# A common stage of projections and decay streams: small pieces of work move ahead of each unit's wait, and their sums move to three banks

## The chip, the core and the metric

The kernel runs on one core of a Trainium2 chip. The metric is the device time of one execution in microseconds; lower is better. The engines are named as the profile names them: PE is TensorE (PEld its weight loads), DVE is VectorE, ACT is ScalarE, POOL is GpSimd, SP is SyncE, which here only issues DMAs. Each engine works through its own instructions in program order and waits on semaphores that other engines or DMAs raise.

## What is computed

Two layers of a diffusion backbone over 1024 latent and 256 context tokens, 1024 wide, in float32. Layer 0 projects the normalised tokens, runs a dense attention and a bidirectional RWKV-7 time mixing side by side, gates both and projects back. Layer 1 does the same with a windowed attention. The change is in layer 0's first stage, which computes the projection and, from part of it, the streams that the time mixing scans:

```python
hx = _rms(x, g_pre) * (1 + sc_x) + sh_x
bx = (hx @ w_in)[..., rwkv columns]                       # 1792 of 3584 columns
p = p + mu * (0.5 * (pp[:, :-2] + pp[:, 2:]) - p)         # mix with both neighbours
r, k, v, zw, za = split(p)
decay = exp(-exp(-softplus(-(w0 + tanh(zw) @ w2)) - 0.5)) # per direction
a = sigmoid(a0 + za @ a2)                                 # per direction
kk = k * k_k / max(norm(k * k_k), 1e-12)
kmod = k * (1 + (a - 1) * k_a)
return r, decay, kk, kk * a, kmod, v
```

## The kernel before

The program is a chain of stages with a barrier between two of them: `projected` (name "in"), `chunked_scan`, `attention`, `closing`, then `projected`, `attention`, `closing` again for layer 1. The change touches only `projected`, and there mostly what only layer 0's call runs (its argument `decay`).

**Units.** The projection is cut into 28 jobs of 128 output columns, and each job into three units: tokens 0-511, 512-1023 and the 256 context tokens. These 84 units are numbered 0 to 83. For a unit PE runs 8 x 3 products (`split_products`, L164: the high and low halves of operands) into one of three accumulators `acc`. The jobs have kinds. A *mix* job (14 of them, for r, k, v and z) is copied to `pad` by ACT, mixed with its neighbours by POOL and DVE (`neighbours`, `mix_job`), and stored to `rkvz`. A *rope* job (queries and keys) is normalised and rotated, and stored. A *value* job is turned and stored. A *gate* job gets a SiLU on ACT and DVE, and is stored. The list `jobs0` sets the order: 2 gate jobs, 1 key job, 1 value job, 4 query jobs, 14 mix jobs, 6 gate jobs.

**Iterations.** All engines walk through one list `order`: first the ten turns of the input ("T"), between them the first units, then ("U", i) for i up to 87. In iteration i PE multiplies unit i, ACT reads unit i-1 (`read`), DVE gates unit i-1 or splits the next job's weights (`split`) or mixes a job whose last unit is i-2, and POOL stores what is ready. So an engine's iteration contains a wait for the unit's product.

**Items and slots.** From unit 40 on the same iterations carry the streams. There are 60 items: for each of four pairs of heads five N items (norm of the keys of 256 tokens) and then ten X items (256 tokens in one direction d). A slot t of an engine holds that engine's pieces of the items around t; `slots(what, i)` says which slots stand in iteration i, and the table `slot_of_unit` gives one slot a unit for the first five and then 27 slots for 20 units. The slots stand at the *end* of each engine's iteration. Slot 0 waits for the z blocks, which `load_z` brings in after POOL's `clear` (iteration 36) has found all heads stored, because the streams' buffers lie where the ropes' buffers were.

An X item goes through the engines like this. PE: two products of 64 rows, `in_aux<-in_tz,in_w2s` (L1142) and `in_aux<-in_za,in_a2s` (L1143), one in the lower and one in the upper half of the array, into two banks of `aux` out of four. ACT, `rates`: tanh and an affine step to `rate`, tanh to `sigs`. DVE, `sums`: a scan to `cum` (L961) and a subtraction to `before` (L963). ACT, `exponentials`: exp(-cum) to `e_to` (L617), exp of `before` (L618), exp(+cum) (L620), and a copy of chunk totals. DVE, `products`: b_, km (L979, an affine step of `sigs`), km times k, and four products into `streams_out` (L986 to L993). POOL, `store_streams`. The last X item of two has a bonus on DVE (L999, L1001) and a turn of V on PE (L1150), which ACT reads (`values_out`). An N item: ACT squares the keys (L585), PE sums the squares (L1132), DVE clamps (L938), ACT takes the reciprocal root and half its square (L592, L594), DVE refines and scales (L944, L946, L950). The sums of squares and V's turns share the single bank `side`.

In one slot t, an engine's pieces belong to items t and t-1:

```python
if item(t)[0] == "X":                # PE
    loras(*item(t)[1:])
if item(t - 1)[0] == "X":            # ACT
    exponentials(*item(t - 1)[1:])
if item(t)[0] == "X":
    rates(*item(t)[1:])
if item(t)[0] == "X":                # DVE
    sums(*item(t)[1:])
if item(t - 1)[0] == "X":
    products(*item(t - 1)[1:])
```

## Time and profile before

| what | value |
|---|---|
| time of the runs, median of 3 | 2562.45 us (2557.42 to 2573.48) |
| time of the profiled execution | 2570.19 us |
| span of its trace, first to last instruction | 2568.4 us |
| mean granted TensorE clock | 0.913 |
| PE busy / DVE / ACT / POOL | 2136.6 / 1292.0 / 905.7 / 723.5 us |

The profiled execution is 1.8 us longer than its span and 7.7 us longer than the median of the runs. Busy time of PE counts matmuls whose ends are modelled, so a busy PE is not PE at its peak. Stage "in" of layer 0 runs from the start to about 657 us; the page's mean over the span says little of it, so the rows below are taken from its stretches.

### The profile page before, as it was taken

To read this page: it belongs to the slowest core of one execution; us is meant where nothing else is said; L and a number is where in the kernel's file an instruction comes from. 1 tells how busy PE (TensorE), PEld (TensorE's weight loads), DVE (VectorE), ACT (ScalarE), POOL (GpSimd) and SP (SyncE) were. 2 spreads that over 40 slices of the span, in tenths; PEclk is the share of its full clock that TensorE was granted. 3 is DMA by queue.
4 is the path that set the end of the run, shared out by engine and by line. 5 is a ranking of instruction groups with operands and counts; after the bars stand their busy time and mean duration, and the time that the engine had idled before them with its cause. 6 is when DMAs were issued, how large, how long until landed. Compare 5 with 4: busy or idle time off the path is not lost. (4 is left out here: it accounts for less than half of the span.)

```text
span 2568.4 us, 61120 instructions
## 1 busy us (share of the span) xinstructions
PE 2136.6 (83%) x26174; PEld 1797.4 (70%) x26174; DVE 1292.0 (50%) x2064; ACT 905.7 (35%) x1765; POOL 723.5 (28%) x786
## 2 busy tenths in 40 slices
PE   3899998787268888887699994993999969999988
PEld 1667876565267777777488884773777758888866
DVE  4335467886344545444354444965636424444422
ACT  2223144465345455553133332223334202333311
POOL 2256322211123232332050001443457315000012
PEclk6999998898589999999799996996999968999989
DMA  8556444553321121210331105534434353111162
GB/s 299 179 144 159 129 143 155 187 182 116 125 90 54 61 70 55 76 53 17 83 107 33 34 21 192 182 110 159 119 103 113 103 129 107 50 53 50 37 202 90
DMA packets 207052, 280.70 MB, mean 109 GB/s; under 512 B 39641, under 2 KB 145017, under 8 KB 205761
## 3 DMA queue, kind: packets, MB, share of 16 engines
q1 hardware_dynamic: 168736, 171.52, 22.1%
q0 software_dynamic: 25680, 81.58, 10.0%
q10 hardware_dynamic: 12368, 23.70, 3.1%
q8 instruction: 209, 3.42, 0.5%
q14 instruction: 59, 0.48, 0.1%
HBM read 188.78 MB, written 87.95 MB: 108 GB/s over the span
## 5 line engine op out<-in xcount | busy, mean ns | idle before, releaser
L164 PE MATMUL in_acc<-in_hi,in_whi 128*128 128x512 f32 (+1 forms) x1024 | 400.6, 391 | 19.6 <-DVE in_lo L840 17.6
L164 PE MATMUL in_acc<-in_lo,in_whi 128*128 128x512 f32 (+1 forms) x1024 | 379.6, 371 | 0.0
L164 PE MATMUL in_acc<-in_hi,in_wlo 128*128 128x512 f32 (+1 forms) x1024 | 379.5, 371 | 0.0
L164 PEld LDWEIGHTS in_acc<-in_hi,in_whi 128*128 128x128 f32 x1024 | 199.3, 195 | 72.3 <-issue 42.2
L164 PEld LDWEIGHTS in_acc<-in_lo,in_whi 128*128 128x128 f32 x1024 | 199.3, 195 | 35.1 <-issue 5.3
L164 PEld LDWEIGHTS in_acc<-in_hi,in_wlo 128*128 128x128 f32 x1024 | 198.6, 194 | 33.1
L1937 DVE TENSOR_REDUCE window_top<-window_score 128x1 f32<-128x640 f32 (+1 forms) x128 | 101.3, 791 | 194.9 <-PE window_score L2020 194.9
L1937 DVE TENSOR_REDUCE dense_top<-dense_score 128x1 f32<-128x640 f32 (+1 forms) x144 | 112.4, 780 | 163.0 <-PE dense_score L2024 163.0
L2062 PEld LDWEIGHTS dense_outs<-dense_V,dense_p 128*128 128x128 f32 x1344 | 169.5, 191 | 8.5 <-ACT dense_p L1905 5.0
L2062 PE MATMUL dense_outs<-dense_V,dense_p 128*128 128x65 f32 x1344 | 169.9, 269 | 0.9 <-ACT dense_p L1905 0.8
L2062 PE MATMUL window_outs<-window_V,window_p 128*128 128x65 f32 x1216 | 164.9, 281 | 1.5 <-ACT window_p L1905 1.1
L2062 PEld LDWEIGHTS window_outs<-window_V,window_p 128*128 128x128 f32 x1216 | 157.6, 200 | 8.7 <-ACT window_p L1905 2.6
L1458 DVE TENSOR_TENSOR scan_X<-scan_X,scan_small 128x512 f32<-128x512 f32 x80 | 55.0, 688 | 173.3 <-PE scan_small L1586 172.2
L1591 PE MATMUL scan_wide<-scan_XT,scan_Y 64*64 64x64 f32 x3200 | 121.9, 225 | 23.2 <-issue 23.1
L2236 POOL MEMSET close_eps<- 128x1 f32 x2 | 0.2, 104 | 481.1 <-POOLq L127 481.1
L1905 ACT ACTIVATE dense_p<-dense_turned 128x512 f32<-128x512 f32 x168 | 96.2, 597 | 107.8 <-PE dense_turned L2048 107.2
L164 PE MATMUL close_acc<-w_hi,close_hi 128*128 128x512 f32 x288 | 117.6, 408 | 18.2 <-DVE close_lo L2310 18.2
L1324 POOL TENSOR_TENSOR scan_DG<-scan_LB,scan_lmask 128x512 f32<-128x512 f32 x20 | 25.4, 1268 | 362.0 <-ACT scan_LB L1371 362.0
L1591 PEld LDWEIGHTS scan_wide<-scan_XT,scan_Y 64*64 64x64 f32 x3200 | 107.8, 137 | 23.5 <-issue 23.5
L1567 PE MATMUL scan_small<-scan_X,scan_off 64*64 64x64 f32 x3200 | 117.8, 225 | 7.5 <-issue 6.6
L1333 POOL TENSOR_TENSOR scan_off<-scan_LA,scan_lmask 128x512 f32<-128x512 f32 x100 | 124.1, 1277 | 0.0
L1567 PEld LDWEIGHTS scan_small<-scan_X,scan_off 64*64 64x64 f32 x3200 | 107.9, 140 | 13.7 <-issue 12.8
(269 smaller groups left out, 5163.8 us busy)
## 6 DMA issues: line engine op xcount, KB each, us to landing
streams<-in_streams_out POOLq DMA_DIRECT2D x40, 512.0 KB, 3.8
scan_L<-streams SPq DMA_DIRECT2D x80, 256.0 KB, 3.6
in_wl<-in_w_mod ACTq DMA_DIRECT2D x32, 512.0 KB, 4.3
in_raw<-in_w_in_even SPq DMA_DIRECT2D x28, 512.0 KB, 4.5
in_raw<-in_w_in_odd SPq DMA_DIRECT2D x20, 512.0 KB, 3.8
close_ga<-gates SPq DMA_DIRECT2D x18, 512.0 KB, 4.0
in_wm<-in_w_mod SPq DMA_DIRECT2D x8, 1024.0 KB, 12.4
gates<-in_outs POOLq DMA_DIRECT2D x32, 256.0 KB, 3.6
```

The lines of the kernel that those rows point to most:

```text
L164: last = pe.matmul(out, a(k), b(k), start=(k == 0 and x == 0), stop=(k == n - 1 and x == 2))
L1324: pool.tensor_tensor(DG[:], LB[:], lmask[:, 0:1, :].to_broadcast([P, NU, HD]), ALU.mult).then_inc(diagonal, 1)
L1333: pool.tensor_tensor(off[s][:, k], triangles, lmask[:, k + 1:k + 2, :].to_broadcast([P, NU, HD]), ALU.mult).then_inc(off_done, 1)
L1458: dve.tensor_tensor(X[s][:], X[s][:], small[s][:], ALU.subtract).then_inc(x_less[s], 1)
L1567: return pe.matmul(small[s][half_of(1 - c), u, :], off[s][half_of(c), k, u, :], X[s][half_of(c), u, :], start=True, stop=True)
L1591: return pe.matmul(wide[s][half_of(1 - c), u, :], Y[s][half_of(1 - c), u, :], XT[j % 3][half_of(1 - c), u, :], start=True, stop=True)
L1905: act.activation(p[:, s % NP_], turned[s % NTURN][:], ACT.Exp, scale=SCALE).then_inc(expd, 1)
L1937: dve.tensor_reduce(top[:, i % NSLOT, x, r:r + 1], score[:, :, 0:width], AXS, ALU.max).then_inc(topped, 1)
L2062: last = pe.matmul(outs[i % 2][:, r * HW:(r + 1) * HW], p[:, s % NP_, r * P:(r + 1) * P], v, start=(k == 0 and r == 0), stop=(k == n - 1 a ...
L2236: pool.memset(eps[:, 0:1], EPS).then_inc(readied, 1)
```

## The change

- **Order of the jobs.** Five mix jobs (both z blocks and the first pair's k, r, v) come first, then key, value and queries, then the other nine mix jobs, then all eight gate jobs. Before, two gate jobs came first and the fourteen mix jobs stood together.
- **Place of the slots.** In each engine's iteration the slots now stand *ahead* of what waits for the unit. They begin with unit 38, 63 slots are spread evenly over units 38 to 84, and none is left for iterations 85 to 87.
- **Distance between the pieces of an item.** They are spread over more slots: PE's products for X at slot t-3, ACT's `rates` at t-1, DVE's `sums` at t, ACT's `exponentials` at t+1, DVE's `products` and POOL's store at t+2. For N: square at t-2, sum of squares at t-1, clamp at t+1, root at t+2, unit keys at t+3.
- **Banks.** An X item's two small products go into the two halves of one bank, `aux[:, n % 3]`, three items deep; both use the same 64 rows of the array. The fourth bank of `aux` and `side` take turns for sums of squares and turned values. `ksq` and `sigs` get three buffers, `km` two per direction.
- **Work.** The subtraction to `before` on DVE and its exp on ACT go: `falls` holds exp(-cum) with a border of ones, and is read at two offsets. DVE's affine step to `km` moves to ACT. `load_z` issues two DMAs fewer, POOL clears `falls` once.

```diff
-    CLEAR_AT, N_AT = 36, 40
+    CLEAR_AT, N_AT, FLUSH = 36, 38, 3
-        slot_of_unit[u] = min(len(items) + 1, max(0, min(u - N_AT, NSG) + max(0, (u - N_AT - NSG) * 27 // 20)))
+        slot_of_unit[u] = min(len(items) + FLUSH, max(0, u - N_AT) * (len(items) + FLUSH) // (NU + 1 - N_AT))
...
+            two = (aux[:, 3], side)
...
                 def rates(b, s, d):
+                    act.wait_ge(lora_a, n + 1)
-                        act.wait_ge(subtracted, n - 1)
+                        act.wait_ge(summed_r, n - 1)
-                    act.activation(sigs[:, h], aux[:, 2 + h, 0:SG], ACT.Tanh, scale=0.5, bias=a0h[:, d, b:b + 1]).then_inc(sig_done, 1)
+                    act.activation(sigs[:, n % 3], aux[:, n % 3, SG:2 * SG], ACT.Tanh, scale=0.5, bias=a0h[:, d, b:b + 1]).then_inc(sig_done, 1)
+                    act.activation(km[:, q % 2, d], sigs[:, n % 3], ACT.Identity, scale=kac[:, b:b + 1], bias=kan[:, b:b + 1]).then_inc(mixed_k, 1)
...
                 def exponentials(b, s, d):
-                    act.activation(e_to[:], cum[:, h], ACT.Exp, scale=-DECAY).then_inc(exp_to, 1)
-                    act.activation(before[:, h], before[:, h], ACT.Exp, scale=-DECAY).then_inc(exp_in, 1)
+                    act.activation(falls[:, d, :, 1 - d:CHUNK + 1 - d], cum[:, h].rearrange("p (c n) -> p c n", n=CHUNK), ACT.Exp,
+                                   scale=-DECAY).then_inc(exp_to, 1)
...
                 def slot(t):
...
+                    if item(t + 1)[0] == "X":
+                        rates(*item(t + 1)[1:])
+                    if item(t - 2)[0] == "N":
+                        root_keys(*item(t - 2)[1:])
+                    if item(t + 2)[0] == "N":
+                        square_keys(*item(t + 2)[1:])
+                    if item(t - 3)[0] == "X" and item(t - 3)[3] == 1:
+                        values_out(*item(t - 3)[1:3])
...
+                    for t in slots(what, i):
+                        slot(t)
                     if 0 <= i - 1 < NU:
                         read(i - 1)
...
-                    for t in slots(what, i):
-                        slot(t)
...
                 def sums(b, s, d):
-                    dve.tensor_tensor(before[:, h], cum[:, h], rate[:, h], ALU.subtract).then_inc(subtracted, 1)
...
                 def products(b, s, d):
-                    dve.tensor_scalar(km[:, d], sigs[:, h], kac[:, b:b + 1], kan[:, b:b + 1], ALU.mult, ALU.add).then_inc(mixed_k, 1)
...
                 def lora_of_w(b, s, d):
                     n, half = n_of(b, s, d), slice(d * HD, (d + 1) * HD)
                     if n >= 3:
                         pe.wait_ge(rate_t, n - 2)
                         pe.wait_ge(sig_done, n - 2)
...
                 def slot(t):
                     if t == 0:
                         pe.wait_ge(tanhed, 1)
+                        squares(0, 0)
+                    if item(t + 3)[0] == "X":
+                        lora_of_w(*item(t + 3)[1:])
+                        lora_of_a(*item(t + 3)[1:])
+                    if item(t + 1)[0] == "N":
+                        squares(*item(t + 1)[1:])
...
+                        for t in slots(what, i):
+                            slot(t)
                         if i < NU:
                             product(i)
...
-    jobs0 = (gates[:2] + key_jobs(QC, AKV, kst0) + value_jobs(QC + AKV * HD, AKV, v0) + query_jobs(0, AH, qst0, 3) + mixes
-             + gates[2:])
+    jobs0 = (mixes[:5] + key_jobs(QC, AKV, kst0) + value_jobs(QC + AKV * HD, AKV, v0) + query_jobs(0, AH, qst0, 3) + mixes[5:]
+             + gate_jobs(GA, gates0, 3))
```

How the instructions stand, at three places. First PE where slot 0 stands; `in_ksq` are the squared keys, whose sum waits for the tanh of z. Before it is between units 40 and 41:

```order
L164 MATMUL in_acc<-in_lo,in_whi 128x512
L164 MATMUL in_acc<-in_hi,in_wlo 128x512
L1132 MATMUL in_side<-in_ksq,in_block 128x256 [waits in0_squared_k,in0_tanhed]
L164 MATMUL in_acc<-in_hi,in_whi 128x256 [waits in0_taken,in0_low,in0_w_low]
L164 MATMUL in_acc<-in_lo,in_whi 128x256
```

Now it is between units 37 and 38:

```order
L164 MATMUL in_acc<-in_lo,in_whi 128x512
L164 MATMUL in_acc<-in_hi,in_wlo 128x512
L1157 MATMUL in_aux<-in_ksq,in_block 128x256 [waits in0_squared_k,in0_tanhed]
L1157 MATMUL in_side<-in_ksq,in_block 128x256 [waits in0_squared_k]
L164 MATMUL in_acc<-in_hi,in_whi 128x256 [waits in0_taken,in0_low,in0_w_low]
L164 MATMUL in_acc<-in_lo,in_whi 128x256
```

The rows read alike; what moved is that they stand three units (72 products) earlier in PE's list, and that two sums follow one another in the two banks.

Second DVE in one X item; `in_cum` is the scan of the decay rates, `in_streams_out` the four streams. Before:

```order
L961 SCALAR_TENSOR_TENSOR in_cum<-in_carry,in_rate 128x256 [waits in0_kd_done,in0_a_done,in0_b_done,in0_rate_done]
L963 TENSOR_TENSOR in_before<-in_cum,in_rate 128x256 [waits in0_summed_r]
L976 SCALAR_TENSOR_TENSOR in_b_<-in_sigs,in_kk 128x256 [waits in0_b_done,in0_kd_done,in0_unit,in0_sig_done]
L979 TENSOR_SCALAR in_km<-in_sigs,in_kac,in_kan 128x256 [waits in0_bon_sum]
L982 TENSOR_TENSOR in_km<-in_km,in_rkv 128x256 [waits in0_rkv_in1,in0_mixed_k]
L986 TENSOR_TENSOR in_streams_out<-in_rkv,in_e_to 128x2x128 [waits in0_exp_to,in0_s_stored0]
L988 TENSOR_TENSOR in_streams_out<-in_kk,in_before 128x2x128 [waits in0_exp_in]
L991 SCALAR_TENSOR_TENSOR in_streams_out<-in_b_,in_cum 128x2x128 [waits in0_b_made,in0_exp_from]
L993 TENSOR_TENSOR in_streams_out<-in_km,in_cum 128x2x128 [waits in0_km_done]
```

Now:

```order
L990 SCALAR_TENSOR_TENSOR in_cum<-in_carry,in_rate 128x256 [waits in0_kd_done,in0_b_done,in0_rate_done]
L1011 SCALAR_TENSOR_TENSOR in_b_<-in_sigs,in_kk 128x256 [waits in0_b_done,in0_unit,in0_sig_done]
L1014 TENSOR_TENSOR in_km<-in_km,in_rkv 128x256 [waits in0_rkv_in0,in0_mixed_k]
L1018 TENSOR_TENSOR in_streams_out<-in_rkv,in_falls 128x2x128 [waits in0_exp_to,in0_s_stored0]
L1019 TENSOR_TENSOR in_streams_out<-in_kk,in_falls 128x2x128
L1022 SCALAR_TENSOR_TENSOR in_streams_out<-in_b_,in_cum 128x2x128 [waits in0_b_made,in0_exp_from]
L1024 TENSOR_TENSOR in_streams_out<-in_km,in_cum 128x2x128 [waits in0_km_done]
```

Two of nine instructions are gone, and the products behind the scan now belong to an older item, whose exponentials ACT does a slot ahead.

Third ACT where a pair's N items give way to its X items; `in_root` is the reciprocal root of an N item, `in_rate` and `in_sigs` the tanhs of an X item. Before:

```order
L592 ACTIVATE in_root<-in_norm 128x256 [waits in0_refined_k,in0_clamped]
L594 ACTIVATE in_ksq<-in_root 128x256 [waits in0_rooted_k]
L602 ACT_TABLE_LOAD [waits in0_subtracted]
L602 ACTIVATE in_rate<-in_aux,in_w0h 128x256 [waits in0_lora_w]
L604 ACTIVATE in_rate<-in_rate,in_halves 128x256 [waits in0_rate_t]
L608 ACTIVATE in_sigs<-in_aux,in_a0h 128x256 [waits in0_mixed_k,in0_lora_a]
L517 ACTIVATE in_pad<-in_acc 128x256 [waits in0_summed,in0_kept,in0_neared]
```

Now:

```order
L627 ACT_TABLE_LOAD [waits in0_summed_r,in0_lora_a]
L627 ACTIVATE in_rate<-in_aux,in_w0h 128x256 [waits in0_lora_w]
L629 ACTIVATE in_rate<-in_rate,in_halves 128x256 [waits in0_rate_t]
L632 ACTIVATE in_sigs<-in_aux,in_a0h 128x256 [waits in0_b_made]
L636 ACTIVATE in_km<-in_sigs,in_kan,in_kac 128x256 [waits in0_bon_sum,in0_sig_done]
L616 ACT_TABLE_LOAD [waits in0_refined_k]
L616 ACTIVATE in_root<-in_norm 128x256 [waits in0_clamped]
L618 ACTIVATE in_khalf<-in_root 128x256 [waits in0_rooted_k]
L542 ACTIVATE in_pad<-in_acc 128x512 [waits in0_summed,in0_kept,in0_neared]
```

Roots and tanhs of different items now alternate, and each change of function set has its own table load. From the tanh of z to the end of the stage ACT's list holds 17 table loads before and 37 now.

## Rows read from the trace of the kernel before

**Rows 1.** Busy time by stretch: length, then PE, PEld, DVE, ACT, POOL (instructions), PE clock, DMA share, GB/s.

```profile
62.00:313.30 251.30, 237.03 (x1288) 177.20 (x1289) 110.58 (x138) 66.29 (x122) 113.49 (x142) 0.97 0.52 152
...
327.10:626.60 299.50, 254.31 (x1254) 201.16 (x1254) 232.28 (x476) 150.28 (x373) 70.54 (x91) 0.91 0.47 153
626.60:672.00 45.40, 5.04 (x20) 2.14 (x20) 25.92 (x67) 14.94 (x44) 7.52 (x14) 0.56 0.40 134
```

**Rows 2.** Waits from 313 to 662 us: who waited for whom, us in total, times, longest.

```profile
PE in_side L1132 <- issue: 20.4, 3, 9.2
...
PE in_side L1150 <- ACT in_vt_out L635: 13.8, 4, 4.6
```

**Rows 3.** Timeline of ACT over one X item: start, us, instruction, idle before it.

```profile
546.31 0.42 ACT L617 ACTIVATE in_e_to<-in_cum 128x256 f32<-128x256 f32 x1 [1.88 <-issue]
...
547.35 0.46 ACT L602 ACTIVATE in_rate<-in_aux,in_w0h 128x256 f32<-128x256 f32 x1
...
551.28 0.42 ACT L617 ACTIVATE in_e_to<-in_cum 128x256 f32<-128x256 f32 x1 [2.31 <-issue]
```

**Rows 4.** Groups of instructions of DVE, 313 to 662 us: count, busy us, mean ns, idle before.

```profile
L963 DVE TENSOR_TENSOR in_before<-in_cum,in_rate 128x256 f32<-128x256 f32 x40 | 19.1, 479 | 1.4
...
L979 DVE TENSOR_SCALAR in_km<-in_sigs,in_kac,in_kan 128x256 f32<-128x256 f32 x40 | 16.3, 407 | 0.0
...
L857 DVE SCALAR_TENSOR_TENSOR in_outs<-in_xs,in_acc 128x512 f32<-128x512 f32 (+1 forms) x18 | 10.7, 593 | 11.1 <-ACT in_xs L523 11.1
```

**Rows 5.** Busy time by stretch, from DVE's first to its last stream instruction.

```profile
322.40:657.30 334.90, 264.05 (x1293) 207.21 (x1291) 258.42 (x548) 169.82 (x422) 78.10 (x105) 0.88 0.48 158
```

**Rows 6.** Groups of instructions of ACT, 313 to 662 us.

```profile
L604 ACT ACTIVATE in_rate<-in_rate,in_halves 128x256 f32<-128x256 f32 x40 | 20.4, 509 | 1.3
...
L618 ACT ACTIVATE in_before<-in_before 128x256 f32<-128x256 f32 x40 | 16.0, 401 | 0.0
...
L592 ACT ACT_TABLE_LOAD x8 | 10.3, 1283 | 1.6 <-ACT in_vt_out L635 1.5
```

**Rows 7.** Timelines of POOL, SP and ACT on the way to slot 0.

```profile
256.14 2.48 POOL L734 DMA_DIRECT2D qst<-in_gain  x4 [1.68 <-DVE in_gain L887]
...
296.45 0.55 POOL L757 MEMSET in_carry<- 128x512 f32 x1
...
306.96 0.50 SPq L439 DMA_DIRECT2D in_tz<-rkvz  x1
...
323.66 1.27 ACT L644 ACTIVATE in_tz<-in_tz 128x1280 f32<-128x1280 f32 x1
```

**Rows 8.** DMA issues: engine, count, KB each, median us to landing.

```profile
qst<-in_gain POOLq DMA_DIRECT2D x32, 128.0 KB, 2.9
```

**Rows 9.** Timeline of PE around units 41, 42 and 46.

```profile
327.15 0.47 PE L164 MATMUL in_acc<-in_hi,in_whi 128*128 128x256 f32 x1
...
330.20 0.60 PE L1132 MATMUL in_side<-in_ksq,in_block 128*128 128x256 f32 x2
330.45 0.58 PE L164 MATMUL in_acc<-in_hi,in_whi 128*128 128x512 f32 x1
...
336.11 0.59 PE L1132 MATMUL in_side<-in_ksq,in_block 128*128 128x256 f32 x2
...
351.31 0.48 PE L1142 MATMUL in_aux<-in_tz,in_w2s 64*128 64x256 f32 x1
351.32 0.48 PE L1143 MATMUL in_aux<-in_za,in_a2s 64*128 64x256 f32 x1
...
351.95 0.50 PE L164 MATMUL in_acc<-in_hi,in_whi 128*128 128x512 f32 x1
```

**Rows 10.** Timeline of DVE, end of the stage.

```profile
656.15 0.41 DVE L991 SCALAR_TENSOR_TENSOR in_streams_out<-in_b_,in_cum 128x256 f32<-128x256 f32 x1
656.49 0.42 DVE L993 TENSOR_TENSOR in_streams_out<-in_km,in_cum 128x256 f32<-128x256 f32 x1
...
657.27 0.48 DVE L1001 SCALAR_TENSOR_TENSOR in_bon<-in_rkv,in_rkc,in_bon 128x256 f32<-128x256 f32 x1
```

More of the change, by code:

```diff
@@ L232, in slots @@
             return range(0)
-        return range(slot_of_unit[i], len(items) + 1 if i == NU + 3 else slot_of_unit[i + 1])
+        return range(slot_of_unit[i], slot_of_unit[i + 1])
     def item(t):
@@ L242, in q_of @@
         return b * NSG + s
+    side_uses = [("N", 0, 0)] if decay else []
+    for t in range(len(items)):
+        if item(t + 1)[0] == "N":
+            side_uses.append(item(t + 1))
+        if item(t - 1)[0] == "X" and item(t - 1)[3] == 1:
+            side_uses.append(("V", *item(t - 1)[1:3]))
+    if decay:
+        side_uses.append(("V", PAIRS - 1, NSG - 1))
     with Stage(nc, name) as st:
@@ L334, in projected @@
             k_all, kk = st.sb("k_all", [P, TOK]), st.sb("kk", [P, TOK])
-            ksq, root, norm = (st.sb(n, [P, 2, SG]) for n in ("ksq", "root", "norm"))
+            ksq = st.sb("ksq", [P, 3, SG])
+            root, khalf, norm = (st.sb(n, [P, 2, SG]) for n in ("root", "khalf", "norm"))
             rkv = st.sb("rkv", [P, 2, 3, SG])
-            rate, sigs, cum, before = (st.sb(n, [P, 2, SG]) for n in ("rate", "sigs", "cum", "before"))
-            e_to, b_, bon = (st.sb(n, [P, SG]) for n in ("e_to", "b_", "bon"))
-            km = st.sb("km", [P, 2, SG])
+            rate, cum = (st.sb(n, [P, 2, SG]) for n in ("rate", "cum"))
+            sigs = st.sb("sigs", [P, 3, SG])
+            falls = st.sb("falls", [P, 2, SG // CHUNK, CHUNK + 1])
+            b_, bon = (st.sb(n, [P, SG]) for n in ("b_", "bon"))
+            km = st.sb("km", [P, 2, 2, SG])
             streams_out = st.sb("streams_out", [P, 2, PT, 4 * P])
@@ L358, in which_of, with side_of, free_side @@
             return 0 if t < NTX else 1
+        def side_of(use, c=None):
+            to = two[side_uses.index(use) % 2]
+            return to[:, 0:SG] if c is None else to[:, c * P:(c + 1) * P]
+        def free_side(eng, use):
+            m = side_uses.index(use)
+            if m < 2:
+                return
+            what, b, s = side_uses[m - 2]
+            eng.wait_ge(clamped if what == "N" else values_read, q_of(b, s) + 1)
         def free_xs(eng, u):
@@ L799, in _ @@
                         store_heads(i - 3)
-                    for t in slots(what, i):
-                        if item(t - 1)[0] == "X":
-                            store_streams(*item(t - 1)[1:])
                 n_mix = sum(job["kind"] == "mix" for job in jobs)
@@ L930, in prepare @@
                     dve.wait_ge(prepared, 6)
[L931 removed]
+                    dve.wait_ge(cleared, 4)
                 def clamp(b, s):
@@ L1040, in _ @@
                         dve.wait_ge(mu_done, 2)
+                    for t in slots(what, i):
+                        slot(t)
                     if is_kind(i - 1, "gate"):
@@ L1054, in _ @@
                         norm_heads(i - 2)
-                    for t in slots(what, i):
-                        slot(t)
             @block.tensor
@@ new lines, in lora_of_w, with lora_of_a @@
+                def lora_of_w(b, s, d):
+                    n, half = n_of(b, s, d), slice(d * HD, (d + 1) * HD)
+                    if n >= 3:
+                        pe.wait_ge(rate_t, n - 2)
+                        pe.wait_ge(sig_done, n - 2)
+                    pe.matmul(aux[:, n % 3, 0:SG], w2s[half, b * P:(b + 1) * P], tz[half, s * SG:(s + 1) * SG], start=True, stop=True
+                              ).then_inc(lora_w, 1)
+                def lora_of_a(b, s, d):
+                    n, half = n_of(b, s, d), slice(d * HD, (d + 1) * HD)
+                    pe.matmul(aux[:, n % 3, SG:2 * SG], a2s[half, b * P:(b + 1) * P], za[half, s * SG:(s + 1) * SG], start=True, stop=True
+                              ).then_inc(lora_a, 1)
@@ L1169, in _ @@
                     else:
+                        for t in slots(what, i):
+                            slot(t)
                         if i < NU:
@@ L1178, in _ @@
                         late_sums(g, k)
-                    for t in slots(what, i):
-                        slot(t)
 def chunked_scan(nc, streams, wcs, vtok, consts, ydir):
```

149 lines of the change are left out of this document (62 added, 87 removed).

## Prediction

> **What bounds the kernel now.** I read the stretches of stage "in" first, because the page's shares mix it with stages that have other limits. Up to 313.3 us, where unit 37 ends, PE is busy for 237 of 251 us at a clock of 0.97: products set the pace there. From 327.1 to 626.6 us, while the streams run beside the products, PE is busy for 254 of 299.5 us and its clock is 0.91; then it has nothing left to do, and DVE works on alone until 657.7 us [rows 1, 10]. So of the 331 us between slot 0 and the stage's end some 45 are PE waiting and 31 are a tail without products. The waits say for whom PE waits in the first part: for ACT to read the bank `side`, and for pieces whose releaser the view can't name, which stand behind a chain through DVE [rows 2]. ACT's timeline shows that chain: one X item goes round in 4.97 us (546.31 to 551.28), and ACT stands idle for 2.31 of them until DVE is done [rows 3]. ACT and DVE take turns on the same item, so neither is full: DVE is busy for 258.4 of its 334.9 us, 77% [rows 5].
>
> **What goes.** On DVE, 40 subtractions and 40 steps to `km`, with means of 479 and 407 ns [rows 4]. Instructions of this width start 0.34 us apart (656.15, 656.49) [rows 10], so 80 of them are worth between 80 x 0.34 = 27 us and the sum of their means, 35 us. I take 30: DVE has 228 us left. On ACT 40 exponentials of 401 ns go, and 40 steps like L604, 509 ns, come [rows 6]: 4 us more. With the new distances each piece needs what the other engine did a slot before, and no longer what it does at that moment. The 4.97 us then stop being a round that must close for each item.
>
> **What is late next: PE.** Products are 5.66 us for 512 tokens (330.45 to 336.11) and 3.05 for 256 (327.15 to 330.20) [rows 9], so a job is 2 x 5.66 + 3.05 = 14.37. Units 38 to 83 are one short unit and 15 jobs: 218.6 us. A sum of squares takes 0.25 (330.20 to 330.45), and 20 are 5 us; a turn of V has as many instructions of 128 rows, and I count 20 of them at the same price, 5 us; the two small products of an X item take 0.64 (351.31 to 351.95), and 40 are 25.6 us [rows 9]. Together 254.2 us for 46 units, or 4.0 for a slot, against DVE's 228 and ACT's 200 (169.8 [rows 5], the 4 us, and 20 more table loads of 1.283 us [rows 6], 25.7). PE is the fullest engine, by some 10%.
>
> **What it costs at the start.** Slot 0 now stands ahead of unit 38, and behind it on PE wait all further products, on ACT the read of unit 37. It needs the z blocks, which can't be loaded before the last heads have landed. Before, that was at 256.14 + 2.48 + 2.9 = 261.5 us [rows 7, 8], long before it was needed. The last query unit is now 32, not 23: three jobs later, 43.1 us, and some 2 us for the small sums between those units: 306.7. POOL then clears, with two long memsets of 0.55 instead of one [rows 7], so that the first z DMA goes at about 308.1, 1.1 us later than the 306.96 of before. Two DMAs of 0.5 fewer give that back. From there to the end of the tanh it took 18 us (306.96 to 324.93) [rows 7], and a square and its sum follow. So PE, which is through with unit 37 at 313.3 as before (the 38 units ahead have the same sizes), waits until about 326.3. This is 13 us of plain loss, which before was covered by units 38 to 40. If the heads land earlier it is less, down to some 6; nothing here makes it much more.
>
> **What it costs at each pair.** Where N items give way to X items, ACT has in each of three slots two table loads, 2.57, a root and its square at 0.4 each, 0.8, and four steps of `rates` at about 0.45, 1.8 [rows 6]: 5.2 us, against PE's 4.0. It falls behind by 3.6 us. PE's sums of squares wait besides for a clamp that stands in DVE's slot of the same number, for which I allow 0.9. Four pairs make 18 us. The lower bound is nothing, since the accumulators let PE run ahead of ACT and DVE by about two units; the upper is twice as much, 36. I take 18, because the nearest rows of PE's waits, 20.4 and 13.8 us over the same stretch [rows 2], are of that size.
>
> **The small products.** Both of an X item now use the same 64 rows of the array. Before, they start 0.01 us apart and take 0.64 together [rows 9]; a sum over 128 rows of the same 256 columns takes 0.25, and two of those, one after the other, 0.50. So from the rows the price is between a gain of 0.14 and a loss of 0.64 for each X item (the second waits for all of the first): -6 to +26 us. I take nothing, nearer to the row with the same columns. The Trainium skill ("TensorE: Matmul & The Clock Gate", Part 3: Packing small matmuls) says that products on few rows run at the same time when they lie in different row groups. The two starts agree with it, the duration does not look like it; by that rule the price would be the upper end, which is a rival below.
>
> **The sum.** 313.3 + 13 + 254.2 + 18 = 598.5 for PE's last product; the last slots stand in the next iteration, ahead of a read and a gate of 0.59 each [rows 4], so DVE ends at 599.7. Before it ended at 657.7 [rows 10]. What follows (last stores, barrier, first load of the scan at 672) keeps its length, and no later stage is touched. So 58.0 us go: 2570.2 - 58.0 = 2512.2 for the profiled execution. This one was 7.7 us above the median of the runs, so the forecast is **2505 us**, 2.2% less.
>
> **Rivals.**
> A. *DVE stays the bound at its old share.* For it: iterations with a split and a mix are uneven, and DVE's scan still waits for ACT. Against it: the waits within one item are gone. 228 / 0.772 = 295 us from about 323: end at 618, 40 us gone: 2522 us.
> B. *The small products really lose their overlap.* 40 x 0.64 = 25.6 us more on the engine that bounds: 2531 us. For it speak the two starts, against it the 0.64 itself.
> C. *ACT's additions fall on the chain.* DVE at its old share, and 25.7 us of table loads and 4 of `km` in series with it, because roots are waited for by unit keys and rates by scans: end at 648, 10 us gone: 2552 us. For it: the loads stand where one item's root lies before another's rates. Against it: ACT has 200 us of work in 270.
> D. *The ring closes at each slot: slower.* The slots now stand ahead of the product on PE and ahead of the read on ACT, so a piece that is late holds back the products too. If PE's pair (0.64), ACT's rates (1.8) and exponentials (1.04 from 546.31 to 547.35 [rows 3]) and DVE's seven instructions (some 2.9) follow one another in each X slot, it takes 6.4 us; 40 of these and 23 other slots of 4.0 make 348, and DVE ends at 675: 17 us more, 2579 us. It decides from (657.7 - 1.2 - 326.3 - 92) / 40 = 5.95 us for an X slot on. Against it: the round of before, with all its waits in one item, took 4.97.
>
> **How the numbers follow.** The forecast has 0.58, A 0.15, B 0.09, C 0.10, D 0.07, and 0.01 is left for what I don't see. A measurement of this kernel tells about 1% (25.6 us) from no change, so faster means below 2537: the forecast, A and B, 0.82. Within 1%: C, and 0.03 of D: 0.13. Slower: 0.05. The range starts where the 18 us vanish and the wait at slot 0 is halved, 2505 - 18 - 7 = 2480, and ends at 2540, beyond B, or where the allowance is doubled and A's part comes on top.
>
> **What would show it.** Right: one wait of PE for the tanh of z of about 13 us between units 37 and 38; PE's last product of the stage near 599 and DVE's end within a few us of it; DVE's busy time in the stage down by some 30 us, at a share of 80% or more; PE's waits below 20 us in all after slot 0; 37 table loads. Wrong: a tail of DVE alone (A), a pair of small products at 1.28 us on PE (B), ACT without idle time and DVE waiting for `rate` and for roots (C), X slots of 6 us with PE waiting in each (D). If unit 37 ended well away from 313 us, the new order of jobs would have done what I took to be nothing.

## The result, and the profile after

The changed kernel takes 2541.76 us (median of 5 runs, 2536.95 to 2546.73) against 2562.45 (five runs as well): a ratio of 0.9919, 95% interval 0.9895 to 0.9943. That is 0.8% less time where 2.2% had been forecast; the median lies 1.8 us beyond the range and within the 1% that counts as no change.

The profiled execution takes 2541.76 us, 28.4 less than that of before. Through the whole study I use one length: from the end of unit 37 on PE to the end of DVE's last instruction of the stage, "the stretch". It holds everything that the change rearranges behind slot 0. From PE's first instruction for the scan to the last of the program, which no kernel here touches, it took 1888.8 us before, 1880.4 after and 1874.6 to 1912.1 in the other profiles, so the stretch tells more than the total of one execution. The two kernels that were profiled twice have stretches 0.2 and 1.4 us apart.

Busy time by stretch, first of before, then of the changed kernel; columns as in [rows 1]:

```profile
313.30:657.80 344.50, 273.15 (x1344) 215.20 (x1343) 264.94 (x551) 171.44 (x425) 80.76 (x107) 0.88 0.49 158
```

```profile
62.00:309.60 247.60, 234.24 (x1286) 175.79 (x1286) 109.69 (x136) 63.07 (x119) 118.66 (x143) 0.98 0.55 158
309.60:637.40 327.80, 283.75 (x1344) 224.62 (x1344) 231.72 (x473) 213.44 (x445) 75.17 (x106) 0.92 0.49 163
```

The stretch went from 344.5 to 327.8, where the forecast's terms make 286.4 (599.7 - 313.3). DVE lost what it was to lose, 33.2 us (30 forecast). ACT grew by 42.0, where 29.7 were forecast. PE has the same 1344 products and is busy 10.6 us *longer*. The tail is gone: PE's last product ends at 635.84, and these are DVE's last rows, against [rows 10]:

```profile
636.56 0.48 DVE L1032 SCALAR_TENSOR_TENSOR in_bon<-in_rkv,in_rkc,in_bon 128x256 f32<-128x256 f32 x1
636.96 0.41 DVE L887 SCALAR_TENSOR_TENSOR in_outs<-in_xs,in_acc 128x256 f32<-128x256 f32 x1
```

So the tail of 31 us went, but PE's last product came 9 us later than before instead of 28 earlier. PE's waits of the changed kernel, against [rows 2]:

```profile
PE in_side L1177 <- DVE in_norm L968: 16.6, 3, 6.7
PE in_aux L1157 <- ACT in_vt_out L663: 11.0, 2, 7.7
PE in_aux L1157 <- ACT in_ksq L609: 7.0, 1, 7.0
PE in_aux L1164 <- ACT in_sigs L632: 4.7, 4, 2.2
PE in_aux L1157 <- DVE in_norm L968: 2.6, 1, 2.6
```

The third is the stall at slot 0. The first two are few and long: they stand where one pair of heads gives way to the next (the last X items of a pair, the first N items of the next), at the three borders between the four pairs. Stretches between the borders and, second, fourth and sixth, the borders:

```profile
331.00:383.00 52.00, 51.10 (x259) 41.11 (x258) 42.06 (x81) 40.24 (x87) 14.94 (x18) 1.00 0.50 169
383.00:397.00 14.00, 2.13 (x8) 1.01 (x6) 13.80 (x28) 4.26 (x12) 6.32 (x8) 0.68 0.76 249
397.00:470.40 73.40, 72.99 (x346) 57.70 (x344) 54.62 (x97) 50.63 (x108) 20.37 (x23) 0.97 0.46 160
470.40:482.00 11.60, 2.09 (x8) 1.17 (x7) 10.77 (x21) 3.91 (x8) 2.93 (x6) 0.63 0.69 224
482.00:551.50 69.50, 67.30 (x320) 53.60 (x318) 43.01 (x98) 48.25 (x99) 10.64 (x20) 0.94 0.46 154
551.50:561.60 10.10, 1.11 (x4) 0.63 (x5) 9.44 (x22) 4.13 (x9) 3.71 (x7) 0.69 0.85 273
```

Between borders PE is busy for 97 to 99% of the time. At a border the roles turn: PE does 2 us of work in 14, and DVE is full. The timeline of DVE and PE over the first border says what DVE does there (start, us, instruction, idle before it):

```profile
382.95 0.59 PE L1157 MATMUL in_side<-in_ksq,in_block 128*128 128x256 f32 x2
...
383.32 0.42 DVE L1011 SCALAR_TENSOR_TENSOR in_b_<-in_sigs,in_kk 128x256 f32<-128x256 f32 x1
...
388.91 0.40 DVE L1011 SCALAR_TENSOR_TENSOR in_b_<-in_sigs,in_kk 128x256 f32<-128x256 f32 x1
...
391.24 1.22 PE L1157 MATMUL in_aux<-in_ksq,in_block 128*128 128x256 f32 x2 [7.70 <-ACT in_vt_out L663]
...
393.29 0.42 DVE L1011 SCALAR_TENSOR_TENSOR in_b_<-in_sigs,in_kk 128x256 f32<-128x256 f32 x1
...
396.16 0.42 DVE L968 TENSOR_SCALAR in_norm<-in_side 128x256 f32<-128x256 f32 x1
...
396.63 0.69 PE L1177 MATMUL in_side<-in_ident,in_rkv 128*128 128x128 f32 x2 [4.17 <-DVE in_norm L968]
396.97 0.78 PE L164 MATMUL in_acc<-in_hi,in_whi 128*128 128x512 f32 x1
```

L1011 opens the products of an X item. PE wrote the first sums of squares of the new pair at 382.95; DVE clamps them at 396.16, after the products of three X items and a mix. This distance is in the order itself: an N item's square stands in PE's slot t-1 and its clamp in DVE's slot t+1, behind that slot's products. DVE is not behind PE in slots, for it begins the products of the square's own slot at 383.32; at the other two borders it does so at 464.80 and 548.97, after squares at 464.25 and 548.02. The two banks are taken in turn by squares (N) and turned values (V); over a border the uses are V3, N0', N1', V4, N2', N3'. N1' waits until ACT has read V3 (three slots after its item, last in its slot). V4, the turn that L1177 makes, waits until DVE has clamped N0', which stands one slot later in DVE's list than the turn in PE's. Both stand in PE ahead of a product, so the products wait.

### The profile page after: what moved, and what is told of

Same layout as the page of the kernel before. It is cut to its first block and busy times, and to the rows that moved or that the text cites. A ratio compares the mean times of both kernels' runs of the same rounds, so it can differ in the third digit from the quotient of the medians.

```text
span 2539.9 us, 60998 instructions
## 1 busy us (share of the span) xinstructions
PE 2140.9 (84%) x26174; PEld 1802.8 (71%) x26174; DVE 1255.4 (49%) x1984; ACT 944.1 (37%) x1782; POOL 723.7 (28%) x787
## 5 line engine op out<-in xcount | busy, mean ns | idle before, releaser
L164 PEld LDWEIGHTS in_acc<-in_hi,in_whi 128*128 128x128 f32 x1024 | 197.9, 193 | 73.3 <-issue 42.5
```

Of the source, the lines that this page charges most:

```text
L164: last = pe.matmul(out, a(k), b(k), start=(k == 0 and x == 0), stop=(k == n - 1 and x == 2))
```

## The experiments

Each ratio is to runs of the kernel before on the same chip. "PE" and "clock" are PE's busy time and granted clock in the stretch. By the timed ratio alone e1, e7, e10, e12 and e14 to e16 differ from the changed kernel; the intervals of the other variants meet its own (e9 is a variant of the kernel before), and what they did is read from the stretch of one profile each.

| kernel | stretch us | PE us | clock | ratio, 95% interval |
|---|---|---|---|---|
| before | 344.5 | 273.2 | 0.88 | 1 |
| changed | 327.8 | 283.8 | 0.92 | 0.9919 (0.9895 to 0.9943) |
| e1 clamp and values a slot earlier | 288.9 | 273.2 | 0.97 | 0.9781 (0.9731 to 0.9830) |
| e5 clamp alone | 298.9 | 277.7 | 0.95 | 0.9839 (0.9773 to 0.9904) |
| e6 values alone | 327.8 | 283.8 | 0.92 | 0.9878 (0.9810 to 0.9946) |
| e13 clamp first in its slot | 324.5 | 286.9 | 0.92 | 0.9934 (0.9893 to 0.9976) |
| e3 no table change for the root | 317.2 | 278.7 | 0.93 | 0.9878 (0.9835 to 0.9921) |
| e8 PE's pieces behind the product | 314.7 | 281.2 | 0.93 | 0.9844 (0.9788 to 0.9900) |
| e9 before, with the new job order | 345.8 | 275.2 | 0.88 | 0.9976 (0.9936 to 1.0015) |
| e4 slot 0 two units later | 318.9 | 281.7 | 0.94 | 0.9890 (0.9858 to 0.9921) |
| e2 four small products together | 330.3 | 274.0 | 0.90 | 0.9941 (0.9910 to 0.9972) |
| e11 one DVE product twice | 344.5 | 293.7 | 0.90 | 0.9982 (0.9938 to 1.0026) |
| e7 = e1 + e4 | 274.5 | 268.2 | 1.00 | 0.9676 (0.9622 to 0.9729) |
| e14 = e7 again | 274.3 | 268.2 | 1.00 | 0.9711 (0.9648 to 0.9774) |
| e12 = e7 + e11 | 289.2 | 272.2 | 0.98 | 0.9797 (0.9727 to 0.9866) |
| e10 = e7 + four together, waits ahead | 271.4 | 252.5 | 0.98 | 0.9717 (0.9669 to 0.9765) |
| e15 = e10 again | 270.0 | 251.1 | 0.99 | 0.9708 (0.9652 to 0.9764) |
| e16 = e10 + squares first on ACT | 271.2 | 252.2 | 0.98 | 0.9726 (0.9672 to 0.9781) |

**e1: the N items and the reads of values a slot earlier.**

```diff
 # DVE, slot t
-if item(t - 3)[0] == "N": unit_keys(*item(t - 3)[1:])
+if item(t - 2)[0] == "N": unit_keys(*item(t - 2)[1:])
+if item(t)[0] == "N": clamp(*item(t)[1:])
 if item(t - 2)[0] == "X": products(...)
-if item(t - 1)[0] == "N": clamp(*item(t - 1)[1:])
 # ACT, slot t: values_out for item(t - 2), first in the slot (was item(t - 3), last);
 #              root_keys for item(t - 1) (was item(t - 2))
```

> Changed kernel with the clamp, the root and the unit keys of an N item one slot earlier (clamp in DVE's slot t, root in ACT's t+1, unit keys in DVE's t+2) and the turned values read by ACT two slots after their item and first in the slot, where they stood three slots after it and last. Theory bank hold: at each of the three borders between pairs PE waits for a read that stands in the next slot of another engine; with the reads a slot earlier the three gaps in PE of 13.9, 11.6 and 10.1 us (35.5) shrink to 1 to 4 us each, and units 38 to 83 take 285 to 297 us instead of 317.8: 20 to 33 us less, about 2510 to 2521 in a run where the changed kernel takes 2541.8. Rival, ACT's lag (its table loads and additions): the gaps stay, since ACT's work is the same, and the time is within 5 us. Rival, place ahead of the product (lockstep): the gaps move to other pieces, less than 10 us gained.

The gaps between products at the three borders fell from 13.9, 11.6 and 10.1 us to 4.6, 4.0 and less than 2, and DVE ended at 599.71. The stretch lost 38.9 us, more than the 20 to 33 expected. ACT's work is not quite the same: it is busy 204.5 us instead of 213.4, with six table loads fewer, so the rival of ACT's lag falls only with e3. Now the two parts alone.

**e5 and e6.**

> Only the N part of the first run: clamp, root and unit keys of an N item one slot earlier; the turned values are read three slots after their item, as in the changed kernel. Theory bank hold: PE's waits for the clamp (16.6 us at the turns, 2.6 at the squares) fall to 2 to 6 us, those of the squares for the read of turned values (11.0 us in two) stay; stage 10 to 20 us shorter, 2522 to 2532 where the changed kernel takes 2541.8. Rival, one chain through both: each border waits for the later of the two, and with one alone less than 6 us is gained.

> Only the other part: ACT reads the turned values two slots after their item and first in the slot; the N items as in the changed kernel. Theory bank hold: the waits of the squares for that read (11.0 us) fall to 0 to 3 us, the turns' wait for the clamp (16.6 us) stays, or grows by up to 5 us as PE comes to it sooner; stage 4 to 11 us shorter, 2531 to 2538. Rival, one chain through both: less than 4 us gained, all of it given back at the next wait for the clamp.

The clamp alone gave 28.9 us of the stretch, more than expected. PE's waits in e5:

```profile
PE in_aux L1157 <- ACT in_vt_out L663: 9.2, 2, 6.0
...
PE in_side L1177 <- DVE in_norm L968: 0.7, 1, 0.7
```

The values alone gave nothing. PE's waits in e6:

```profile
PE in_side L1177 <- DVE in_norm L968: 24.5, 3, 10.8
...
PE in_aux L1157 <- DVE in_norm L968: 5.4, 1, 5.4
```

The wait for ACT's read is gone and has turned, in full, into a longer wait for the clamp: the two stand in one chain, and the clamp ends last. But the read is not free: with the clamp early, it is worth another 10.0 us (298.9 to 288.9). Expected for e6 were 4 to 11; the rival was right.

**e13: only the clamp's place inside its slot.**

```diff
 # DVE, slot t
+if item(t - 1)[0] == "N": clamp(*item(t - 1)[1:])
 if item(t - 2)[0] == "X": products(...); bonus_of(...)
-if item(t - 1)[0] == "N": clamp(*item(t - 1)[1:])
```

> Changed kernel with the clamp in the same slot of DVE (one after its item) but ahead of the products and the bonus of that slot, nothing else moved. The fifth run moved it both a slot earlier and ahead of the products, and its stage ended 25.3 us sooner (612.1 instead of 637.4). Theory, place in the slot: what PE waits for is the clamp's queue neighbours in its own slot (an X item's products, 3 to 4 us, and a bonus, 0.9), once or twice a border: 10 to 18 us sooner, stage end 619 to 628. Rival, number of the slot: DVE's backlog of earlier slots stands ahead of it either way, less than 6 us.

3.3 us: the rival again. The timelines of DVE at the same border show why, first e13, then e1:

```profile
384.53 2.58 DVE L1011 SCALAR_TENSOR_TENSOR in_b_<-in_sigs,in_kk 128x256 f32<-128x256 f32 x1
390.16 0.40 DVE L1011 SCALAR_TENSOR_TENSOR in_b_<-in_sigs,in_kk 128x256 f32<-128x256 f32 x1
394.54 0.42 DVE L968 TENSOR_SCALAR in_norm<-in_side 128x256 f32<-128x256 f32 x1
```

```profile
382.78 2.54 DVE L1011 SCALAR_TENSOR_TENSOR in_b_<-in_sigs,in_kk 128x256 f32<-128x256 f32 x1
388.37 0.40 DVE L968 TENSOR_SCALAR in_norm<-in_side 128x256 f32<-128x256 f32 x1
```

In the changed kernel three X items' products stand between the square and its clamp, in e13 two, in e1 one (the squares are at 385.79 and 384.28; the first of these items has begun just before). Each item left out brings the clamp forward. In e13 the turns' wait for the clamp fell from 16.6 to 8.1 us, but the squares still wait 9.4 for the read of the turned values (11.0 before) and 5.6 instead of 2.6 for a clamp, and PE is busy 3.2 us longer.

**e3: ACT without table changes for the root.**

```diff
-act.activation(root[:, q % 2], norm[:, q % 2], ACT.Abs_reciprocal_sqrt)
+act.activation(root[:, q % 2], norm[:, q % 2], ACT.Exp, scale=-1.0)
```

> Changed kernel with ACT's reciprocal square root of the keys replaced by an exponential, so that ACT need not change its table for N items; the keys' norms are left out of the computation by that. Theory bank hold: some 18 to 36 table loads of 1.28 us go from ACT (23 to 46 us of its time), but PE's gaps at the borders are set by DVE's slots and by the read of turned values, so 3 to 10 us are gained. Rival, ACT's lag: the border gaps go with the loads, 20 to 35 us gained.

All but one of the 37 table loads go, and 48.0 us of ACT's time; the stretch loses 10.6. PE's waits at the borders stay as they were:

```profile
PE in_side L1177 <- DVE in_norm L968: 16.7, 3, 6.7
PE in_aux L1157 <- ACT in_vt_out L663: 9.4, 2, 6.8
```

So the loads cost about 10 us and are not what holds PE at the borders. PE's four waits for `in_sigs`, 4.7 us in the changed kernel, are gone, and PE is busy 5.1 us less, at a slightly higher clock (0.93).

**e8: PE's pieces behind the product.** In PE's iteration the loop over the slots moves behind `product(i)`, `measure` and `turn_back`.

> Changed kernel with PE's pieces behind the product of their iteration instead of ahead of it; the other engines' pieces, all distances and banks as in the changed kernel. Theory bank hold: each wait at a border begins a product (3.0 or 5.7 us) later against the same read, but the chain through the banks has four waits in a row, so of the 35.5 us in three gaps 8 to 17 us go, and the stall at slot 0 shrinks by 5.7: 10 to 22 us gained, 2520 to 2532. Rival, lockstep of all engines' slots: PE's products that DVE, ACT and POOL take later move with it, and less than 5 us is gained.

13.1 us of the stretch, within what was expected: the border gaps are 9.4, 10.2 and 5.2 us. Standing ahead of the product costs, but the distance to the clamp costs more.

**e9: the order of jobs alone**, put into the kernel before.

> The kernel before with the changed kernel's order of jobs and nothing else (five mixes first, the gates last). In the changed kernel unit 37 ended at 309.6 us where it had been 313.3. Theory: the order of jobs is what gave these 3.7 us, and the load of z is stored earlier, so that the stall at slot 0 (unit 39 or 40 here) is shorter; with DVE the bound behind it the stage ends 2 to 8 us earlier: 2554 to 2561 where the kernel before takes 2562.5. Rival: unit 37 ends sooner only because other pieces were moved; here 313 to 314 and no gain.

Nothing: unit 37 ends at 312.3 instead of 313.3, and the stretch is 1.3 us longer. In the changed kernel and its variants, which are alike up to there, it ended anywhere from 308.8 to 314.1. The 3.7 us lie within the spread of that moment; my theory here falls, and the prediction had it right.

**e4: slot 0 two units later** (`N_AT` 40 instead of 38).

> Changed kernel with slot 0 two units later (N_AT 40 instead of 38). The stall of 8.5 us ahead of unit 38 waits for the loads of z and their tanh, which land at the same time: with PE two units further by then it falls to 0 to 2 us. Theory: PE is the bound, so 4 to 8 us gained of the 8.5, since the slots are then 5 per cent closer together and the border gaps may grow by 0 to 4 us. Rival, DVE still sets the end: nothing gained, or up to 11 us lost with the work two units later.

The stall at slot 0 goes, and the stretch loses 8.9 us, a little more than expected; the borders stay (11.1, 8.2 and 13.0 us).

**e2: the small products of two directions together.**

```diff
-if item(t + 3)[0] == "X":
-    lora_of_w(*item(t + 3)[1:]); lora_of_a(*item(t + 3)[1:])
+if item(t + 3)[0] == "X" and item(t + 3)[3] == 1:
+    for lora in (lora_of_w, lora_of_a):
+        lora(*item(t + 2)[1:]); lora(*item(t + 3)[1:])
```

> Changed kernel with the four small products of a segment's two directions issued together, w of d=0 and w of d=1, then a of d=0 and a of d=1, so that neighbours in the queue stand on different row halves and write different banks; d=0's move one slot later. Theory serial small products: a pair's gap between units falls from 0.99 to about 0.6 us, 40 times, 12 to 17 us less, with the border gaps as before. Rival, the longer gap is a wait and not the product: nothing gained, within 4 us; or up to 5 us lost, since ACT's tanh of d=0 now stands one slot behind its products instead of two.

Inconclusive by its time: PE's busy time fell by 9.8 us at a lower clock, but the wait for ACT's `in_sigs` rose from 4.7 to 12.4 us, and the stretch grew by 2.5. It was taken up again in e10.

**e7: e1 with slot 0 two units later**, and two flush slots instead of three.

> Both parts of the first run, slot 0 two units later (N_AT 40) and two flush slots instead of three. The first run's stall at slot 0 is 9.7 us and the later slots left it two borders of 4.0 and 4.6 us. Theory: PE is the bound, so 5 to 9 us gained on the first run, about 2505 (2498 to 2513). Rival, DVE is now near enough to the bound that two units less of room cost as much: within 3 us of the first run.

```profile
310.10:584.60 274.50, 268.19 (x1344) 214.50 (x1343) 228.77 (x473) 201.87 (x437) 77.14 (x106) 1.00 0.58 195
```

14.4 us less in the stretch than e1, more than the stall and more than the 5 to 9 expected: no stall is left at slot 0, PE waits 2.5 us in four places, is busy for 98%, and its clock stays at 1.00 to its last product. The ratio is 0.9676; e1's, from another set of runs, was 0.9781.

**e10: e7 with four small products together**, their two waits ahead of all four (in e2 each `w` had its own).

> The seventh kernel (both parts, N_AT 40) with the four small products of two directions issued together, w and w, then a and a, on alternating row halves, with their two waits ahead of all four. In the second run four took 1.7 us with one pair beside each other, and serial pairs take 2 x 1.1. Theory: each two pairs now cost PE 1.4 to 1.5 us, so 20 x 0.5 to 0.8 = 10 to 16 us go, less what PE waits at the reads of the sums behind: 4 to 14 us less than the seventh kernel, about 2490 to 2499. Rival: the wait for ACT's reads, which took 12.4 us in the second run, eats it: within 3 us of the seventh or up to 5 slower.

```profile
309.50:580.90 271.40, 252.53 (x1344) 207.37 (x1343) 230.04 (x473) 201.72 (x437) 76.69 (x105) 0.98 0.58 197
```

PE is freed of 15.7 us, and the stretch loses 3.1, just short of what was expected. PE has 19 us of idle time now: it is no longer what sets the pace alone.

**e11 and e12: DVE's product for `b` done twice**, in the changed kernel and in e7.

```diff
+dve.scalar_tensor_tensor(b_[:], sigs[:, n % 3], 1.0, kk[:, cols], ALU.add, ALU.mult).then_inc(again, 1)
+dve.wait_ge(again, n + 1)
 dve.scalar_tensor_tensor(b_[:], sigs[:, n % 3], 1.0, kk[:, cols], ALU.add, ALU.mult).then_inc(b_made, 1)
```

> Changed kernel with DVE's product of each X item that makes b done twice: 40 more instructions of 0.42 us and a wait between the two, 17 to 20 us of DVE's time. Theory bank hold: DVE has slack between the borders; at each border one or two of its items stand in the chain that PE waits for, so 1 to 6 us are lost. Rival, DVE sets the pace of the slots: 14 to 20 us lost.

> The same doubling in the seventh kernel, whose PE waits no more at the borders and whose stage is 53 us shorter, with DVE busy some 85 per cent of it. Theory: PE is the bound and the banks' reads have a slot of room: 0 to 8 us lost. Rival, DVE is the bound there: 14 to 20 us lost.

Both went against my theory. In e11 DVE has 16.6 us more and the stretch 16.7; in e12 17.0 and 14.7:

```profile
310.00:654.50 344.50, 293.65 (x1344) 232.08 (x1344) 248.30 (x513) 213.86 (x445) 75.94 (x105) 0.90 0.46 155
```

```profile
308.80:598.00 289.20, 272.21 (x1344) 217.88 (x1342) 245.72 (x513) 201.97 (x437) 76.58 (x106) 0.98 0.55 185
```

In e11 the border gaps are as in the changed kernel (13.5, 10.1, 10.3); what grows lies between them, and 9.9 of the 16.7 us are PE's busy time, at a lower clock. In e12 PE's waits and ACT's behind them are:

```profile
PE in_side L1159 <- ACT in_ksq L609: 9.0, 3, 5.0
```

```profile
ACT in_sigs L632 <- DVE in_b_ L1013: 14.3, 9, 3.1
```

In e7 these are 0.6 and 6.9 us. At the longest of PE's waits ACT's squares stand behind its `in_sigs`, which waits 3.1 us for DVE's product, so the delay reaches PE through ACT. Against e7 PE waits 7.6 us longer in all, DVE's tail grows by 3.1, and 4.0 are PE's busy time at a lower clock: together the 14.7. An addition to this chain comes out almost in full, although DVE is idle for 29% of the stretch in the changed kernel and 17% in e7. PE fullest and DVE decisive are both true.

**e14, e15, e16: the best three on one chip.** e16 moves ACT's `square_keys` from the last place of its slot to the front, where only the read of turned values stands ahead of it.

> The seventh kernel again, beside the next two on one chip: stage end 580 to 589, about 0.968 of the kernel before (0.962 to 0.973).

> The tenth kernel again, beside the seventh: its stage ended 3.7 us sooner, with a stall of 6.2 us at the squares of one border. If the four products together are worth it, 1 to 8 us less than the seventh on the same chip; else no difference within the intervals.

> The tenth kernel with ACT's square of the next keys first in its slot instead of fourth: in the tenth PE waits 8.5 us in four for these squares. Theory: they go, and with them a restart at the lower clock: 4 to 9 us sooner than the tenth, stage end 572 to 577. Rival, the squares wait for the load of k, not for ACT's queue: nothing gained, and ACT's other pieces stand behind that wait, up to 10 us lost.

e15's stretch is 4.3 us shorter than e14's, but the timed ratios, 0.9708 and 0.9711, do not tell them apart. In e16 PE's wait for the squares (8.5 us in e15) is gone and stands one step on:

```profile
PE in_side L1180 <- DVE in_norm L968: 10.4, 3, 6.1
```

So nothing is gained (271.2 us against 270.0), where 4 to 9 were expected; the rival, a wait for the load of k, isn't seen either. All three beat both kernels, by 2.7 to 2.9% against before.

## Why the prediction was wrong

The forecast's stretch was 13 + 254.2 + 18 + 1.2 = 286.4 us; the measured 327.8 part in the same way. PE's work at full clock is e7's 268.2; what PE was busy beyond that, 15.6, is the lower clock; its idle time is 44.0, of which 7.0 at slot 0, 1.5 in the tail and 35.5 elsewhere.

| term | forecast | measured | difference |
|---|---|---|---|
| wait at slot 0 | 13 | 7.0 | -6.0 |
| PE's work | 254.2 | 268.2 | +14.0 |
| the same work at a lower clock | 0 | 15.6 | +15.6 |
| PE's other waits | 18 | 35.5 | +17.5 |
| DVE's tail | 1.2 | 1.5 | +0.3 |

**The step that failed** is "PE's sums of squares wait besides for a clamp that stands in DVE's slot of the same number, for which I allow 0.9". The borders were the right place; the waiter, the slot and the size were not. Where one pair gives way to the next, turned values stand between the squares on the two banks, and what waits longest is PE's turn of V (16.6 us in three; the squares wait 2.6 for a clamp). The clamp that it needs stands in DVE's next slot, and two slots after its square. Between square and clamp DVE does three X items' products and a mix, a split or gates, 12.8 to 13.3 us at each border, with both engines level in slots. PE idles there for 11.9 + 9.5 + 9.0 = 30.4 us (from the six rows above), where 0.9 for each of four pairs had been allowed. I had also taken one wait where there are two in a chain, the clamp and the read of the turned values (11.0 us). e1 took both away and its stretch is 288.9, 2.5 us from the forecast; DVE ended at 599.71, where the forecast had 599.7. Part of that nearness is luck, since in e1 the small products cost more, and the other waits less, than forecast.

**ACT's additions**, the other 3.6 us per pair, 14.4 in all, had the right order of size: with the loads gone (e3) the stretch is 10.6 us shorter. But only 4.7 of it are PE's waits; about as much is the lower clock.

**The clock** was left out. PE's busy time for the same products is 268.2 us at 1.00, 283.8 at 0.92 and 293.7 at 0.90. Each border stall is followed by a unit that begins at the lower of the clock's two levels: the granted clock is 0.50 (1.2 GHz) from 396.97 to 401.50, 481.99 to 486.90 and 561.61 to 565.40. The unit that starts at 396.97 ends at 404.89, after 7.9 us where 5.7 is usual. A term for waits needs this beside it, here 15.6 us beside 42.5 of waits.

**The small products** were taken as nothing, with bounds of -6 and +26. Their rows in the changed kernel, against [rows 9]:

```profile
354.55 0.70 PE L1164 MATMUL in_aux<-in_tz,in_w2s 64*128 64x256 f32 x2
355.08 0.59 PE L1169 MATMUL in_aux<-in_za,in_a2s 64*128 64x256 f32 x2
355.60 0.39 PE L164 MATMUL in_acc<-in_hi,in_whi 128*128 128x256 f32 x1
```

The second now starts when the first is nearly through, and a pair takes 1.05 us, not 0.64. In e1 30 pairs take 1.06 each; five times two pairs of opposite halves stand in one iteration and take 1.07 together. That makes 37.2 us where 25.6 were counted, 11.6 of the 14.0 that PE's work was over. In e15 four on alternating halves take 1.1:

```profile
357.40 0.70 PE L1167 MATMUL in_aux<-in_tz,in_w2s 64*128 64x256 f32 x4
357.94 0.60 PE L1172 MATMUL in_aux<-in_za,in_a2s 64*128 64x256 f32 x4
358.47 0.44 PE L1180 MATMUL in_aux<-in_ident,in_rkv 128*128 128x128 f32 x2
```

Over the stretch that is 17.1 us of PE (268.2 to 251.1), more than all of that excess. I chose the row with the same columns (128 rows, 0.25) over the two starts 0.01 us apart; the starts were the better evidence. The Trainium skill's rule ("TensorE: Matmul & The Clock Gate", Part 3: Packing small matmuls), set aside there, agrees with these rows.

**What was right.** The stall at slot 0, its place and its cause. PE idled there for 7.0 us (8.5 from unit 37 to unit 38), not 13: the clears ran at 301.67, five microseconds sooner than worked out, and from the first load of z to the end of the tanh it took 13.1 us instead of 18, while unit 37 ended 3.7 sooner. The last thing that ACT waited for there were the constants, which are loaded behind z:

```profile
301.67 0.53 POOL L786 MEMSET in_carry<- 128x512 f32 x1 [1.47 <-DMA qst<-in_gain]
...
302.95 0.34 SPq L465 DMA_DIRECT2D in_tz<-rkvz  x1
...
313.47 1.28 ACT L672 ACT_TABLE_LOAD   x1 [8.59 <-DMA in_a0h<-in_a_b]
314.76 1.27 ACT L672 ACTIVATE in_tz<-in_tz 128x1280 f32<-128x1280 f32 x1
...
316.58 1.19 PE L1157 MATMUL in_aux<-in_ksq,in_block 128*128 128x256 f32 x2 [6.98 <-ACT in_ksq L609]
```

Right too were DVE's relief, the end of the tail, the order of jobs as nothing, and the 37 table loads (18 for the root, 19 for other functions). Two signs were not met: DVE's share of 80% or more (71%) and PE's waits below 20 us behind slot 0 (35.5).

**The rivals.** A, DVE at its share of 77%, didn't come in that form (71%, no tail), but its core held: DVE's time still counts almost in full (e11, e12), and I had called it slack. B was real, at under half its size (11.6 of 25.6 us). C, 29.7 us of additions in series, falls with e3, which gives back 10.6. D falls with the stretches between borders, where PE hardly waits; its fear of pieces that stand ahead of products was right at the borders alone, 13.1 us by e8.

**What stays open.** The doubled product, with the wait between its two halves, lengthens both DVE's list and the chain that ACT's `in_sigs` waits for, so e11 and e12 don't tell a full DVE from a long chain. That PE, ACT and DVE pass the same item round with one slot of room is argued, not shown. In e11 the 16.7 us were not followed through the slots between the borders.

## What to carry to other kernels

When pieces are moved by slots of an order written by hand, find for each wait the slot of the release in the *other* queue, and count what stands ahead of it in work and not in slot numbers: here two slots from square to clamp were some 13 us of DVE's work, though both engines were level. Do this where the order changes too, as between two pairs, and not only within its regular part. A pair of buffers shared in turn by two kinds of use ties each to the slower reader of the other, and taking away one of two such waits may give nothing (e6) until the other goes too (e1). And before calling an engine slack because of its idle share, do one of its instructions twice (which lengthens its chain as well as its list).

## What the runs showed of the hardware

**A wait between two small products undoes their overlap when it isn't met yet.** In e2 a wait stands ahead of the second `w` of each group of four. One group, with the instruction of ACT that this wait is for (the view joins neighbouring instructions, of which each product has two):

```profile
357.54 0.47 ACT L632 ACTIVATE in_sigs<-in_aux,in_a0h 128x256 f32<-128x256 f32 x1 [0.60 <-DVE in_b_ L1011]
...
357.57 1.03 PE L1164 MATMUL in_aux<-in_tz,in_w2s 64*128 64x256 f32 x3
358.16 0.48 PE L1169 MATMUL in_aux<-in_za,in_a2s 64*128 64x256 f32 x1
...
359.18 0.44 PE L1177 MATMUL in_aux<-in_ident,in_rkv 128*128 128x128 f32 x2
```

ACT ends at 358.01. The second `w` starts only behind it, beside the first `a`, 0.6 us in, and the group takes 1.6 us to the turn at 359.18. In 11 of e2's 20 groups the same wait stands there and the group takes 1.06 or 1.07 us. In e15, with the waits ahead of all, both `w` run beside each other and then both `a`, in 1.06 or 1.07 in all 20 groups (rows above).

**POOL's long additions hold DVE.** Beside each of the 8 such additions of POOL in the stretch of the changed kernel, one instruction of DVE lasts two microseconds longer, until POOL is through. One of them stands in the first border:

```profile
383.31 2.61 POOL L729 TENSOR_TENSOR in_near<-in_pad 128x1282 f32<-128x1282 f32 x1 [1.05 <-ACT in_pad L542]
...
383.65 2.54 DVE L1014 TENSOR_TENSOR in_km<-in_km,in_rkv 128x256 f32<-128x256 f32 x1
```

The product for `km`, 0.42 us at its other places, takes 2.54 here, and two such microseconds lie in PE's stall of 13.9. The Trainium skill ("SBUF — State Buffer", SBUF: two separate sides) calls it an exclusive lock on a pair of ports that DVE and POOL share, held for a whole instruction; the rows agree.
